# Pool layer: group weights rounded as far as used, memory attention steps behind the group product, output product waiting tile by tile

**Trace summary.** One profiled execution on the slowest core, in us unless ns is written; L12 is line 12 of the kernel. 1 busy time (PEld: TensorE's weight loads), 2 busy tenths in 40 slices (PEclk: granted clock), 3 DMA queues, 4 the chain that ended last, 5 costly groups with the idle time before them and its releaser, 6 DMA issues.

```text
span 2898.6 us, 45827 instructions
## 1 busy us (share of the span) xinstructions
PE 2779.2 (96%) x19446; PEld 2588.6 (89%) x19446; DVE 1775.1 (61%) x2143; ACT 1210.9 (42%) x1617; POOL 10.9 (0%) x21
## 2 busy tenths in 40 slices
PE   8989989999999999999999999999998999899998
PEld 6888889999998889899998899988997899899876
DVE  7866687767665577764445545456556556545764
ACT  6445433333434433443333333344344444444554
POOL 0000000000000000000000000000000000000000
PEclk9989999999999999999999999999999999999999
DMA  9977805877677347854555555564554545565233
GB/s 336 369 279 269 289 30 193 286 262 274 221 262 185 102 160 258 284 168 162 202 178 195 193 179 184 184 208 145 182 176 155 177 154 181 178 189 160 84 109 128
DMA packets 316851, 574.68 MB, mean 198 GB/s; under 512 B 22399, under 2 KB 61639, under 8 KB 315288
## 3 DMA queue, kind: packets, MB, share of 16 engines
q1 hardware_dynamic: 314034, 561.56, 57.9%
q0 software_dynamic: 2192, 10.77, 1.1%
q10 hardware_dynamic: 470, 0.16, 0.0%
HBM read 568.24 MB, written 4.21 MB: 197 GB/s over the span
## 4 chain that ended last, share of the span: by engine, by line
PE 84%; DVE 10%; ACT 3%; issue 2%; DMA 1%; ACTq 0%; DVEq 0%
PE tile_ps L934 77%; PE misc_ps L934 7%; DVE w_lo L1806 4%; ACT w_hi L1400 1%; DVE probs_t L1877 1%; DMA w_raw<-in_w_in 1%; PE misc_ps L1102 0%; DVE probs_t L1897 0%; DMA w_raw<-in_w_mem_kv 0%; DVE stats L2097 0%; ACT mem_t L1613 0%; DVE strip_wide L1897 0%; DVE gla_var L2247 0%; DVE nsa_probs L2093 0%; DVE o_hi L2081 0%
## 5 line engine op out<-in xcount | busy, mean ns | idle before, releaser
L1806 DVE TENSOR_TENSOR w_lo<-w_raw,w_hi 128x1024 fp32r<-128x1024 f32 x866 | 1021.3, 1222 | 910.8 <-ACT w_hi L1400 909.8
L1400 ACT ACTIVATE w_hi<-w_raw 128x1024 fp32r<-128x1024 f32 x866 | 868.6, 1051 | 1235.6 <-PE tile_ps L934 1178.6
L934 PE MATMUL tile_ps<-h_hi,w_hi 128*128 128x256 f32 x3952 | 657.4, 288 | 35.3 <-DVE w_lo L1806 16.5
L934 PE MATMUL tile_ps<-h_hi,w_lo 128*128 128x256 f32 x3952 | 646.9, 285 | 0.0
L934 PE MATMUL tile_ps<-h_lo,w_hi 128*128 128x256 f32 x3952 | 646.5, 285 | 0.0
L934 PEld LDWEIGHTS tile_ps<-h_hi,w_hi 128*128 128x128 f32 x3952 | 555.8, 194 | 43.3 <-issue 23.6
L934 PEld LDWEIGHTS tile_ps<-h_hi,w_lo 128*128 128x128 f32 x3952 | 554.0, 194 | 0.0
L934 PEld LDWEIGHTS tile_ps<-h_lo,w_hi 128*128 128x128 f32 x3952 | 553.6, 194 | 0.0
L1877 DVE SCALAR_TENSOR_TENSOR probs_t<-w_raw,c_act,probs_t 128x512 f32<-128x512 f32 x240 | 180.2, 751 | 6.9
L934 PE MATMUL tile_ps<-w_hi,h_hi 128*128 128x512 f32 x352 | 111.3, 397 | 4.8 <-DVE w_lo L1806 4.8
L934 PE MATMUL tile_ps<-w_lo,h_hi 128*128 128x512 f32 x352 | 109.4, 392 | 0.0
(11 more groups left out here) (368 smaller groups left out, 2770.0 us busy)
## 6 DMA issues: line engine op xcount, KB each, us to landing
w_raw<-in_w_in SPq DMA_DIRECT2D x89, 1024.0 KB, 5.3
w_raw<-in_ffn_w_in SPq DMA_DIRECT2D x88, 1024.0 KB, 5.1
w_raw<-in_ada_w SPq DMA_DIRECT2D x80, 1024.0 KB, 5.2
w_raw<-in_w_out SPq DMA_DIRECT2D x48, 1024.0 KB, 5.1
w_raw<-in_ffn_w_down SPq DMA_DIRECT2D x44, 1024.0 KB, 5.1
w_raw<-in_b_w_in SPq DMA_DIRECT2D x33, 1024.0 KB, 5.2
w_raw<-in_a_w_in SPq DMA_DIRECT2D x32, 1024.0 KB, 5.5
w_raw<-in_w_kv SPq DMA_DIRECT2D x24, 1024.0 KB, 5.1
```

Source lines behind the costliest of these rows:

```text
L934: return nc.tensor.matmul(o, l, r, start=start, stop=stop, skip_group_check=True)
L1400: f(w_hi[s_ % 2][:, hf], w_raw[r % 4][:, hf], ACT.Copy).then_inc(cut_hi, 1)
L1806: ins = v.tensor_tensor(w_lo[s_ % 2][:, hf], w_raw[r % 4][:, hf], f32(w_hi[s_ % 2][:, hf]), ALU.subtract)
```

**Starting point.**

| | us |
|---|---|
| time, median of 3 runs | 2897.89 (2897.55 to 2900.99) |
| span of the profiled execution | 2898.6 |
| busy: PE / VectorE / ScalarE | 2779.2 / 1775.1 / 1210.9 |
| mean granted TensorE clock | 0.981 |
| chain that ended last: PE / VectorE / ScalarE | 84% / 10% / 3% |

**Computes.**

```python
def multiscale_pool(u, w_pool, scale):
    ...
    pooled = jnp.stack(outs, axis=2).astype(u.dtype)          # 4 groups of 384 channels
    mixed = jnp.einsum('bsgc,gcd->bsgd', pooled, w_pool).reshape(b, s, POOL_W)
    return mixed * scale

def pool_layer(x, mem, norm_g, w_in, w_pool, pool_scale, mem_g, w_mem_kv, w_out):
    h = rmsnorm_2(x, norm_g)
    proj = h @ w_in
    u, zu, qm, zm = jnp.split(proj, [POOL_W, 2 * POOL_W, 2 * POOL_W + MEM_W], axis=-1)
    y_pool = multiscale_pool(u, w_pool, pool_scale) * jax.nn.silu(zu)
    qm = qm.reshape(b, s, MEM_HEADS, HEAD_DIM) * (HEAD_DIM ** -0.5)
    y_mem = memory_attention(qm, mem, mem_g, w_mem_kv) * jax.nn.silu(zm)
    return x + jnp.concatenate([y_pool, y_mem], axis=-1) @ w_out   # 1536 + 512 wide
```

**Patch.**

`w_hi` and `w_lo` are made in two halves of the columns that a piece has (1152 for `pool_w`, 2048 elsewhere as before). The nine memory attention steps are put into six groups of 2, 2, 2, 1, 1, 1 and go behind the first six pieces of `pool_out` on all three engines; `pool_w` has none. TensorE no longer waits for all `pool_w` tiles ahead of `pool_out`, but at chunks 0, 3, 6 and 9 of its first tile, for the tile that holds them.

```diff
--- before.py
+++ after.py
@@ -221,6 +221,7 @@
 LANDED = []
 KIND = []
 SPLIT_AT = []
+USED = []
 BEFORE = {"split": [0], "plain": [0], "ada": [0], "strip": [0]}
 STRIP_RING = {}
 _in_slot = [0] * 4
@@ -258,6 +259,7 @@
     _g.at.append(len(LANDED))
     if _g.split:
         SPLIT_AT += range(_p, _p + _g.tiles * _g.kp)
+        USED += [_g.kc * _g.width] * (_g.tiles * _g.kp)
     _p += _g.tiles * _g.kp
     _s += _g.tiles * _g.kp * _g.split
     _t += _g.tiles
@@ -655,6 +657,14 @@
                     do()
                 return
 
+        def in_groups(steps, sizes):
+
+            at_ = [sum(sizes[:k]) for k in range(len(sizes))]
+            assert sum(sizes) == len(steps)
+            return [lambda a=a, n=n: [do() for do in steps[a:a + n]] for a, n in zip(at_, sizes)]
+
+        MEM_A_GROUPS = (2, 2, 2, 1, 1, 1)
+
         def by_fours(steps, n):
 
             groups = [lambda k=k: [do() for do in steps[4 * k:4 * k + 4]] for k in range(n)]
@@ -663,6 +673,11 @@
         def per(i, n):
 
             return 0 if isinstance(i, int) and i == 0 else i * n
+
+        def halves(s_):
+
+            n = USED[s_] // 2
+            return slice(0, n), slice(n, 2 * n)
 
         def all_taken(eng, g):
 
@@ -1314,11 +1329,18 @@
                 all_taken(pe, G["pool_zm"])
                 pe.wait_ge(ld_mkv, 32)
 
-            mem_a = attention_steps("mem_a")
-            product("pool_w", lambda tb, k: pool_hi[:, 3 * tb + k, :], lambda tb, k: pool_lo[:, 3 * tb + k, :],
-                    between=[None, lambda: (mem_a_ready(), mem_a[0]()), mem_a[1], mem_a[2]])
-            all_taken(pe, G["pool_w"])
-            product("pool_out", *o, chunk_ready=mem_chunk("mem_a"), between=mem_a[3:])
+            mem_a = in_groups(attention_steps("mem_a"), MEM_A_GROUPS)
+            product("pool_w", lambda tb, k: pool_hi[:, 3 * tb + k, :], lambda tb, k: pool_lo[:, 3 * tb + k, :])
+
+            def pooled_or_mem(k):
+
+                if k >= DC - MEM_H:
+                    return fin("mem_a") if k == DC - MEM_H else []
+                t = G["pool_w"].t0 + k // 3
+                return [(taken[t % 2], t // 2 + 1)] if k % 3 == 0 else []
+
+            product("pool_out", *o, chunk_ready=pooled_or_mem,
+                    between=[lambda: (mem_a_ready(), mem_a[0]())] + mem_a[1:])
             product("nsa_kc", *h, chunk_ready=turned_norm("kv"))
             turn_ks = rotations("nsa_ks", cst("rot_nsa"), [ks[:, c, :] for c in range(NSA_G)], "nsa_ks")
             turn_kw = rotations("nsa_kw", cst("rot_nsa"), [kw[:, c, :] for c in range(NSA_G)], "nsa_kw")
@@ -1396,7 +1418,7 @@
 
                     act.wait_ge(piece_done, SPLIT_AT[s_ + i * g.body * g.kp - 2] + 1)
 
-                for hf in (slice(0, 1024), slice(1024, 2048)):
+                for hf in halves(s_):
                     f(w_hi[s_ % 2][:, hf], w_raw[r % 4][:, hf], ACT.Copy).then_inc(cut_hi, 1)
 
             def cut_first(g, e):
@@ -1750,9 +1772,9 @@
 
             product("pool_qm", copy_to(lambda i, tb, g: mem_q[:, :, :], pre=[(pl_lo, 1)]), between=[pool_high])
             product("pool_zm", copy_to(lambda i, tb, g: mem_z[:, :, :], ACT.Silu))
-            mem_a = attention_steps("mem_a")
-            product("pool_w", between=[None] + mem_a[0:3])
-            product("pool_out", later=squares("kv"), between=mem_a[3:] + [lambda: tables(1)])
+            mem_a = in_groups(attention_steps("mem_a"), MEM_A_GROUPS)
+            product("pool_w")
+            product("pool_out", later=squares("kv"), between=mem_a + [lambda: tables(1)])
             norm("kv")
             product("nsa_kc", copy_to(lambda i, tb, g: kc[:, :, :], pre=[(at_fin, FIN0["nsa"])]))
             product("nsa_vc", copy_to(lambda i, tb, g: vc[:, :, :]))
@@ -1801,7 +1823,7 @@
 
             def cut(g, i, s_, p, r):
 
-                for e, hf in enumerate((slice(0, 1024), slice(1024, 2048))):
+                for e, hf in enumerate(halves(s_)):
                     dve.wait_ge(cut_hi, 2 * s_ + e + 1 + per(i, 2 * g.body * g.kp))
                     ins = v.tensor_tensor(w_lo[s_ % 2][:, hf], w_raw[r % 4][:, hf], f32(w_hi[s_ % 2][:, hf]), ALU.subtract)
                 ins.then_inc(cut_lo, 1)
@@ -2410,9 +2432,9 @@
 
             all_taken(dve, G["pool_zm"])
             dve.wait_ge(pl_lo, 1)
-            mem_a = attention_steps("mem_a")
-            product("pool_w", pool_take, between=[None] + mem_a[0:3])
-            product("pool_out", residual("pool_out"), between=mem_a[3:] + [lambda: tables(1)])
+            mem_a = in_groups(attention_steps("mem_a"), MEM_A_GROUPS)
+            product("pool_w", pool_take)
+            product("pool_out", residual("pool_out"), between=mem_a + [lambda: tables(1)])
             norm("kv")
             def z_sum(n_, a):
```

**Estimate beforehand.** TensorE was taken to set the pace, fed by VectorE and ScalarE, standing still where VectorE comes last. The terms -12.4 - 2.9 + 2.5 + 2.9 = -9.9 us gave 2888.0 us, between 2885 and 2892.

**Outcome.** The kernel needs nearly the same time, 0.27% less.

The changed kernel takes 2892.83 us (median of 17 runs, 2887.84 to 2897.82); 17 runs of the kernel before beside them took 2901.07 us (2897.15 to 2905.07). The ratio is 0.9973, 95% interval 0.9966 to 0.9980: faster by 0.27%, some 8 us. The forecast was 2888.0 us, between 2885 and 2892: the direction holds, the range doesn't.

What follows compares the result with a forecast made beforehand.

Steps and rivals of the forecast that it cites:

- The output product starts as soon as the fourth group tile is multiplied: Ahead of the output product: TensorE starts it near 2208.4 when the fourth tile ends, instead of 2220.82, 12.4 us earlier.
- the waits ahead of the third and fourth tiles: In the group product: TensorE waits an estimated 1.9 and 0.9 us for evictions of 2.9 us each.
- The clock stays up behind the group product: Output product's first piece: the granted clock of 0.51 for 6 us no longer occurs, saving about 2.9 us.
- Given back behind the output product's first pieces: Behind those pieces: three score steps cost about 2.5 us, and waits for normalised units an estimated 0.3, 1.2 and 1.4 us.
- Later work moves up rigidly: After the moved memory steps: later work keeps the whole -9.9 us, since TensorE leads there as before.
- The level it was counted from: Whole kernel before the change: 2897.89 us, median of three runs, from which the forecast gain was taken.
- The way it might not have been faster: At three doubled groups TensorE waits about 6.5 us each, 19.5 in all, clock falling: 2900 us; same 0.06, slower 0.01.

**Why the direction was right and the range wrong.**

**What made the kernel faster.** The main cause is the tile-by-tile wait ahead of the output product. Before, TensorE waited 9.14 us for VectorE to evict all four group tiles, with a softmax step and a rounding remainder between the evictions, and behind that wait the granted clock, the share of TensorE's full clock that the profile shows, was 0.51 for 6 us. With the tile-by-tile wait alone, memory steps and rounding as before, the stretch from the group product to the last value matmuls was 57.70 us instead of 63.85, which is 6.15 of the 8.44 us that the whole change brings (55.41), and the kernel took 0.9981 of its time before (0.9968 to 0.9994). With the other two parts and without it the stretch was 61.03 us and the ratio 0.9990 (0.9978 to 1.0003), with a median time 6.6 us above that of the whole change. Built up in this order the parts bring 6.15 us (wait), 1.11 us (rounding as far as used) and 1.18 us (the moved steps). Moved alone, the memory steps shortened the stretch by 2.35 us, and the time stood at 0.9997 (0.9987 to 1.0007). The sizes of the parts carry the chance of one execution each: two kernels that waited 4.20 and 4.21 us ahead of the output product took 8.22 and 7.08 us for its first four chunks, so each share is uncertain by some 1.1 us. That leaves the tile-by-tile wait the largest part, and the order of the other two open. The smaller rounding was never run alone.

**The output product starts as soon as the fourth group tile is multiplied: wrong.** The prediction had the output product begin 15.9 us after the first group-product matmul, without a wait. Up to there it was near: the waits ahead of the third and fourth tiles were 1.50 and 0.61 us where it estimated 1.9 and 0.9, and the fourth tile ended at 16.1 us, but the output product began at 18.32. The output product's first tile writes into one of the two PSUM buffers, the one that the third group tile had used, and the eviction of the third tile stood on VectorE behind a full-size remainder of 2.36 us. TensorE waited 2.27 us for it. The data of the first chunks were long ready; the wait for this buffer is the term that the prediction left out. With the third eviction put ahead of that remainder the start moved to 17.85 us and coincided with the remainder's end. So the earlier start is worth 9.98 us, not 12.4.

**The clock stays up behind the group product: right, in part by luck.** The first four chunks of the output product took 5.58 us instead of 8.30: 2.72 us against the 2.9 forecast. The prediction expected no wait there. One of 2.27 us came, and in this profile it left the clock at 1.00; but a wait of 1.82 us further on lowered it in five of eight profiles, so the runs don't show that a wait of 2.27 us always leaves it up. Where the start waited 4.2 to 5.3 us, in four of the kernels tried, the same chunks took 7.1 to 8.2 us.

**Given back behind the output product's first pieces, where the memory steps now stand: right in kind, too large.** Forecast were 2.5 us for the three score steps that come over from the group product and 2.9 us of waits, 5.4 in all. From the output product's start to the last value matmuls the changed kernel took 37.09 us, the kernel before 35.55 - 2.72 = 32.83 at full clock: 4.26 us given back. The mis-sized term is the waits: TensorE idles 1.05 us there and not 2.9. The other 3.2 us are matmul time, somewhat more than the 2.5 (from the end of the first piece to the last value matmuls TensorE was busy for 27.25 us before and for 30.46 us after). The sum is -9.98 - 2.72 + 4.26 = -8.44 us, against -9.9 forecast.

**Later work moves up rigidly: right but for one place.** Ahead of the output product's third tile TensorE waits 1.82 us for VectorE in both kernels. In the profile after the change the clock fell to 0.56 behind it, in the one before it stayed at 1.00, and 1.6 us went there. The two profiles had begun the group product 1.6 us apart the other way, so the spans differ by 8.5 us.

**The level it was counted from: too low.** The prediction took the gain off 2897.89 us, the median of three runs. Seventeen runs of the same kernel had 2901.07 as their median and spread over 8 us. Either error alone would have stayed inside the range of 2885 to 2892: the right level with the forecast gain makes 2901.07 - 9.9 = 2891.2, the forecast level with the measured gain 2897.89 - 8.4 = 2889.5. The two together make 2892.6, and 2892.83 was measured. The range of 7 us was narrower than the spread of one kernel's runs.

**The way it might not have been faster** was that TensorE would stand some 6.5 us in each group of two memory steps, 19.5 us in all, with a falling clock. The window over those groups shows 1.05 us of idle and a clock of 1.00. The 2900 us named for this case doesn't follow from its terms either: -12.4 - 2.9 + 2.5 + 19.5 us make some 2904.6, without the falling clock.

**What to carry to other kernels.**

A product's start hangs on two things: its operands, and the PSUM buffer that its first tile writes into; follow the buffer back to the tile that had it last and look where VectorE's program puts that eviction. A wait for everything ahead of a product is worth replacing by waits per chunk before steps are moved about: here that wait put VectorE's softmax step and fourth eviction on TensorE's path, and replacing it was the largest part of the gain. And an effect of a few microseconds in a kernel of 2.9 ms is read from the length of the stretch itself, not from the ends of two profiles, and a forecast of the whole time needs a level from more than three runs.

**What the runs showed of the hardware.**

A wait of one length lowered the clock in some kernels' profiles and not in others. The 1.82 us ahead of the output product's third tile stands in all eight kernels profiled, before, after and the six experiments; in five the granted clock fell behind it and in three it stayed at 1.00. Windows over the first 3.5 us behind that wait, with the tile-by-tile wait alone and with all columns rounded:

```profile
2270.90:2274.40 3.50, 3.41 (x10) 2.68 (x11) 1.01 (x2) 3.34 (x6) 0.00 (x0) 0.63 0.93 295
```
```profile
2271.70:2275.20 3.50, 3.47 (x15) 2.90 (x16) 1.03 (x1) 3.35 (x6) 0.00 (x0) 1.00 0.86 296
```

The count of matmuls in the same 3.5 us is 10 against 15. The Trainium skill, TensorE: Matmul & The Clock Gate, Part 1 (The HAM clock gate), says that the gate's watch runs free of the program, so that one kernel shows different numbers of slow matmuls from run to run; this case's traces agree as far as they go, one execution of each of eight kernels, with clocks of 0.56, 0.63 and 1.00 behind a wait of one length. The fall cost about 1.6 us: from the third tile's first matmul to the start of its thirtieth pair TensorE took 13.3 us in the three profiles without it and 14.9 us in the five with it. The cost of a longer wait varied too: behind waits of 4.20 and 4.21 us ahead of the output product the first four chunks took 8.22 and 7.08 us, against 5.58 at full clock. By the group product's start, up to which TensorE's work is the same in all of them, the eight profiles lay between 2190.89 and 2195.58 us; what made that spread was not followed.

Shortening VectorE's remainder from 1024 to 576 columns took the pair from 2.36 to 1.43 us, where a plain share of the columns gives 1.33. A single such instruction took 0.75 us for 576 columns and 1.22 us for 1024, which fits 1.05 ns a column and a fixed 0.15 us. The Trainium skill, Perfetto Trace Analysis, section Optimizing Scalar/DVE Operations, gives a fixed cost of about 60 ns for a VectorE instruction on SBUF and about twice that in profiled latency; the 0.15 us measured here are of that size, somewhat above twice 60 ns.
